# One opening stage in place of three: constants, first modulation and first norm together

### What is the reference?

```python
    c_act = jax.nn.silu(c)
    for i in range(DEPTH):
        mod = c_act @ w_ada[i] + b_ada[i]
        sh1, sc1, g1, sh2, sc2, g2 = [m[:, None, :] for m in jnp.split(mod, 6, axis=-1)]
        h = rmsnorm(x, mix_norm[i]) * (1.0 + sc1) + sh1
        ...
            y = fox_mixer(h, fox_w_in[j], fox_b_f[j], fox_q_norm[j], fox_k_norm[j], fox_w_out[j])
        ...
        x = x + g1 * y
```

### What was edited?

The three stages become one, `opening`, with one set of loads queued in the order in which they are used. x, the gain and the constants are loaded between the weight blocks. The chunks are formed in the order scale, shift, gate. The bias is no longer a ninth matmul: its row is loaded into all partitions of `mod` (128 rows of 12 KB), and VectorE adds each PSUM chunk to it, in place of ScalarE's copy. The squares, the root and the product of x with rstd and factor are done while PE forms later chunks; the shift is added after the fourth chunk. PE transposes the normed tiles after the fifth chunk and forms the sixth after that. The ring takes the room of the projection's output (`qkv`), the normed rows that of the attention's output. The loads of the next stage's first two weight pieces are issued after the last block.

```diff
--- before.py
+++ after.py
@@ -99,76 +99,120 @@
-def constants(nc, a, g):
...
-def modulation(nc, g, name, c_dram, w_dram, b_dram):
...
+def opening(nc, g, name, a, gain, ring, h, early_loads):
+    ORDER, SLOTS, SHIFT, SCALE = (2, 3, 0, 1, 4, 5), 3, 0, 1
+    w_dram = a["w_ada0"]
+    with Stage(nc, name) as s:
+        c_col, c_rep = s.sb("c_col", [P, 2, KD]), s.sb("c_rep", [P, KD, P])
+        square, gain_row, factor = s.sb("square", [P, D]), s.sb("gain_row", [P, D]), s.sb("factor", [P, D])
+        ms, mean, root, rstd = (s.sb(x, [P, TILES]) for x in ("ms", "mean", "root", "rstd"))
+        acc, pt = s.ps("acc", [P, SLOTS, BANK]), s.ps("pt", [P, 2, KD, P])
+        c_in, gain_in, bias_in, ident_in, x_in, rest_in = (s.sem(x) for x in ("c_in", "gain_in", "bias_in", "ident_in", "x_in", "rest_in"))
+        w_in = [s.sem(f"w_in{u}") for u in range(SLOTS)]
+        acted, rep, squared, summed, biased = (s.sem(x) for x in ("acted", "rep", "squared", "summed", "biased"))
+        ready, rooted, shifted, turned, kept = (s.sem(x) for x in ("ready", "rooted", "shifted", "turned", "kept"))
+        mod = g.mod[:].rearrange("p j d -> p (j d)")
+        def columns(n):
+            return mod[:, ORDER[n] * BANK:(ORDER[n] + 1) * BANK]
         with s.block() as block:
             @block.sync
             def _(sp):
+                def load(n):
+                    sp.dma_start(ring[:, n % SLOTS], w_dram[ORDER[n]]).then_inc(w_in[n % SLOTS], 16)
+                sp.dma_start(c_col[:], a["c_both"]).then_inc(c_in, 16)
+                load(0)
+                sp.dma_start(mod, a["b_ada"].partition_broadcast(P)).then_inc(bias_in, 16)
+                load(1)
+                sp.dma_start(g.x[:], a["x"].rearrange("o (t p) d -> p (o t) d", p=P)).then_inc(x_in, 16)
+                sp.dma_start(gain_row[:], gain).then_inc(gain_in, 16)
+                load(2)
+                sp.dma_start(g.ident[:], a["ident"]).then_inc(ident_in, 16)
+                sp.dma_start(g.causal[:], a["causal"]).then_inc(rest_in, 16)
+                sp.dma_start(g.iota[:], a["iota"]).then_inc(rest_in, 16)
+                for n in range(SLOTS, len(ORDER)):
+                    sp.wait_ge(summed, n - SLOTS + 1)
+                    load(n)
+                early_loads(sp)
+                sp.wait_ge(rest_in, 32)
+            @block.tensor
+            def _(pe):
+                def sum_(n):
+                    pe.wait_ge(w_in[n % SLOTS], 16 * (n // SLOTS) + 16)
+                    if n >= SLOTS:
+                        pe.wait_ge(biased, n - SLOTS + 1)
+                    for k in range(KD):
+                        last = nc.tensor.matmul(acc[:, n % SLOTS], c_rep[:, k], ring[:, n % SLOTS, k], start=(k == 0), stop=(k == KD - 1))
+                    last.then_inc(summed, 1)
+                pe.wait_ge(rep, 1)
+                for n in range(len(ORDER) - 1):
+                    sum_(n)
+                pe.wait_ge(ident_in, 16)
+                for t in range(TILES):
+                    pe.wait_ge(shifted, t + 1)
+                    if t >= 2:
+                        pe.wait_ge(kept, 2 * (t - 1))
+                    for k in range(KD):
+                        last = nc.tensor.transpose(pt[:, t % 2, k], h[:, t, k * P:(k + 1) * P], g.ident[:])
+                    last.then_inc(turned, 1)
+                sum_(len(ORDER) - 1)
             @block.scalar
             def _(act):
+                act.wait_ge(c_in, 16)
                 nc.scalar.activation(g.c_act[:], c_col[:], ACT.Silu).then_inc(acted, 1)
+                act.wait_ge(x_in, 16)
+                for t in range(TILES):
+                    if t:
+                        act.wait_ge(squared, t)
+                    nc.scalar.activation(square[:], g.x[:, t], ACT.Square, accum_out=ms[:, t:t + 1]).then_inc(squared, 1)
+                act.wait_ge(ready, 1)
+                nc.scalar.activation(root[:], mean[:], ACT.Sqrt).then_inc(rooted, 1)
+                for t in range(TILES):
+                    act.wait_ge(turned, t + 1)
+                    for half in range(2):
+                        ks = slice(half * KD // 2, (half + 1) * KD // 2)
+                        nc.scalar.copy(g.hT[:, ks, t * P:(t + 1) * P], pt[:, t % 2, ks]).then_inc(kept, 1)
             @block.vector
             def _(dve):
+                v = nc.vector
+                then = Chain(dve, s.sem("order"))
+                def add_bias(n):
+                    dve.wait_ge(bias_in, 16)
+                    dve.wait_ge(summed, n + 1)
+                    v.tensor_tensor(columns(n), acc[:, n % SLOTS], columns(n), ALU.add).then_inc(biased, 1)
                 dve.wait_ge(acted, 1)
+                v.tensor_copy(c_rep[:], g.c_act[:, 0].unsqueeze(2).to_broadcast([P, KD, P])).then_inc(rep, 1)
+                dve.wait_ge(squared, TILES)
+                then(v.tensor_scalar(mean[:], ms[:], 1.0 / D, EPS, ALU.mult, ALU.add))
+                v.tensor_scalar(mean[:], mean[:], 0.0, None, ALU.max).then_inc(ready, 1)
+                add_bias(0)
+                add_bias(1)
+                dve.wait_ge(gain_in, 16)
+                dve.wait_ge(biased, 2)
+                then(v.scalar_tensor_tensor(factor[:], g.mod[:, SCALE], 1.0, gain_row[:], ALU.add, ALU.mult))
+                dve.wait_ge(rooted, 1)
+                then(v.reciprocal(rstd[:], root[:]))
+                for t in range(TILES):
+                    then(v.scalar_tensor_tensor(h[:, t], g.x[:, t], rstd[:, t:t + 1], factor[:], ALU.mult, ALU.mult))
+                add_bias(2)
+                add_bias(3)
+                dve.wait_ge(biased, 4)
+                for t in range(TILES):
+                    v.tensor_tensor(h[:, t], h[:, t], g.mod[:, SHIFT], ALU.add).then_inc(shifted, 1)
+                add_bias(4)
+                add_bias(5)
@@ -3019,10 +3063,7 @@
-        constants(nc, a, g)
-        modulation(nc, g, "ada0", a["c_both"], a["w_ada0"], a["b_ada"])
         fox(nc, g, a)
@@ -3082,7 +3123,8 @@
                 return lambda h: part[:, :, bass.ds(h * FOX_DK, FOX_DK)]
             into = EarlyWeights(nc, "fox_in", pieces_of(a["fox_w_in"], HALF, range(KD), lambda t, c: qkv[:, t, c]), (raw[:, 0], raw[:, 1]))
-            normed(nc, g, "fox_norm", "rms", a["mix_gain"][0], early_loads=into.load)
+            ring = qkv[:].rearrange("p t n -> p (t n)").rearrange("p (u k n) -> p u k n", k=KD, n=BANK)
+            opening(nc, g, "opening", a, a["mix_gain"][0], ring, o, into.load)
             project_rows(nc, g, "fox_in", g.hT, KD, into, beside=beside)
             out_of = EarlyWeights(nc, "fox_out", pieces_of(a["fox_w_out"], HALF, range(KD)), (raw[:, 0], raw[:, 1]))
```

More of the change, by code:

```diff
@@ L99, in __call__ @@
         self.eng.wait_ge(self.sem, self.n)
-def constants(nc, a, g):
-    with Stage(nc, "const") as s:
-        loaded = s.sem("loaded")
+def opening(nc, g, name, a, gain, ring, h, early_loads):
[13 more added lines that the diff above has]
+            return mod[:, ORDER[n] * BANK:(ORDER[n] + 1) * BANK]
         with s.block() as block:
@@ L144, in _ @@
             @block.scalar
             def _(act):
-                act.wait_ge(small, 32)
+                act.wait_ge(c_in, 16)
                 nc.scalar.activation(g.c_act[:], c_col[:], ACT.Silu).then_inc(acted, 1)
[L148 to L152, removed]
+                act.wait_ge(x_in, 16)
@@ L154, in _ @@
             @block.vector
             def _(dve):
-                nc.vector.memset(ones[:], 1.0).then_inc(rep, 1)
-                dve.wait_ge(acted, 1)
[L158 to L171, removed]
+                v = nc.vector
```

### What does the profiler show before the change?

One profiled execution on the slowest core, in us unless ns is written; L12 is line 12 of the kernel. 1 busy time (PEld: TensorE's weight loads), 2 busy tenths in 40 slices (PEclk: granted clock), 3 DMA queues, 4 the chain that ended last, 5 costly groups with the idle time before them and its releaser, 6 DMA issues. The chain is left out here.

```text
span 3472.7 us, 45244 instructions
## 1 busy us (share of the span) xinstructions
PE 2983.3 (86%) x15499; PEld 2428.5 (70%) x15499; DVE 2434.2 (70%) x3981; ACT 1306.5 (38%) x2212; POOL 815.9 (23%) x603
## 2 busy tenths in 40 slices
PE   6898969996799599969679839798879999999995
PEld 2786756665677466636457738788768888888884
DVE  1675776555677665569867568798867777787777
ACT  1324524442555154412422213356523333333331
POOL 0001100130021001200022113566723343343341
PEclk9999989997899799979789969899989999999997
DMA  5681177984303699722000112353488888888884
GB/s 202 248 311 52 56 258 303 362 339 159 106 7 134 229 370 350 287 80 85 10 28 1 56 61 61 117 182 124 147 284 331 317 329 325 320 319 324 317 331 167
DMA packets 220932, 702.23 MB, mean 202 GB/s; under 512 B 21708, under 2 KB 100556, under 8 KB 201956
## 3 DMA queue, kind: packets, MB, share of 16 engines
q1 hardware_dynamic: 173832, 478.91, 38.3%
q0 software_dynamic: 46944, 221.27, 17.5%
HBM read 643.97 MB, written 56.13 MB: 202 GB/s over the span
## 5 line engine op out<-in xcount | busy, mean ns | idle before, releaser
L456 PE MATMUL peer_chunks_low<-peer_chunks_down_hi,peer_chunks_bent_hi 128*128 128x512 f32 x768 | 299.1, 389 | 2.6 <-DVE peer_chunks_bent_lo L2935 2.5
L458 PE MATMUL peer_chunks_low<-peer_chunks_down_hi,peer_chunks_bent_lo 128*128 128x512 f32 x768 | 300.5, 391 | 0.0
L457 PE MATMUL peer_chunks_low<-peer_chunks_down_lo,peer_chunks_bent_hi 128*128 128x512 f32 x768 | 300.3, 391 | 0.0
L2809 POOL DMA_INDIRECT peer_chunks_got_up<-in_peer_u_rows,peer_rows_at x128 | 201.3, 1573 | 289.7 <-DVE peer_chunks_got_up L2939 265.3
L456 PE MATMUL peer_chunks_risen<-peer_h_hi,peer_chunks_up_hi 128*128 128x384 f32 x640 | 216.0, 338 | 3.6 <-DVE peer_chunks_up_lo L2916 3.6
L458 PE MATMUL peer_chunks_risen<-peer_h_hi,peer_chunks_up_lo 128*128 128x384 f32 x640 | 215.7, 337 | 0.0
L457 PE MATMUL peer_chunks_risen<-peer_h_lo,peer_chunks_up_hi 128*128 128x384 f32 x640 | 215.4, 337 | 0.0
L2815 POOL DMA_INDIRECT peer_chunks_got_down<-in_peer_v,peer_rows_at x128 | 131.5, 1028 | 271.8 <-DVE mod L2951 265.3
L2951 DVE SCALAR_TENSOR_TENSOR mod<-peer_chunks_got_down,peer_chunks_shares,mod 128x1024 f32<-128x1024 f32 x128 | 163.7, 1279 | 5.4 <-DMA peer_chunks_got_down<-in_peer_v,peer_rows_at 1.3
L456 PEld LDWEIGHTS peer_chunks_low<-peer_chunks_down_hi,peer_chunks_bent_hi 128*128 128x128 f32 x768 | 144.3, 188 | 31.8 <-issue 3.7
L458 PEld LDWEIGHTS peer_chunks_low<-peer_chunks_down_hi,peer_chunks_bent_lo 128*128 128x128 f32 x768 | 144.1, 188 | 30.1
(11 more groups left out here) (658 smaller groups left out, 8491.9 us busy)
## 6 DMA issues: line engine op xcount, KB each, us to landing
moe_raw<-in_moe_gate_up SPq DMA_DIRECT2D x32, 2048.0 KB, 9.7
hT<-in_peer_v SPq DMA_DIRECT2D x128, 512.0 KB, 5.4
hT<-in_peer_u SPq DMA_DIRECT2D x112, 512.0 KB, 6.9
fox_o<-in_side_w SPq DMA_DIRECT2D x80, 512.0 KB, 5.8
peer_w<-peer_ahead_stage SPq DMA_DIRECT2D x24, 1024.0 KB, 7.3
peer_chunks_weights<-peer_w SPq DMA_DIRECT2D x128, 192.0 KB, 5.2
mla_o<-in_side_w SPq DMA_DIRECT2D x40, 512.0 KB, 5.3
moe_raw_dn<-in_moe_down SPq DMA_DIRECT2D x16, 1024.0 KB, 9.9
```

The lines of the kernel that those rows point to most:

```text
L456: nc.tensor.matmul(out, l_hi, r_hi, start=start, stop=False)
L457: nc.tensor.matmul(out, l_hi, r_lo, start=False, stop=False)
L458: return nc.tensor.matmul(out, l_lo, r_hi, start=False, stop=stop)
L2809: pool.indirect_dma_start(got_up[:, c % GOT], None, a["peer_u_rows"], bass.IndirectOffsetOnAxis(ap=rows_at[:, c:c + 1], axis=0)).then_inc( ...
```

### How fast was the old version?

| what | value |
|---|---|
| median of 3 runs | 3478.72 us (3469.97 to 3478.81) |
| the profiled execution: its time, and its span | 3476.24 us, 3472.7 us |
| PE, DVE, ACT, POOL busy in the whole span | 86%, 70%, 38%, 23% |
| first stage, constants and x | 0 to 10.6 us |
| second stage, modulation | 10.6 to 71.7 us |
| third stage, first norm | 71.7 to 91.4 us |
| fourth stage, fox_in, first PE work | 94.5 us |

### What was predicted before the run?

The prediction took the opening stages' turn-taking as the bound: the projection's stage would begin near 63 us instead of 91.48, 28 us earlier, plus perhaps one or two from the clock, giving 3449 us, range 3440 to 3458.

### What happened to the run time?

Change in run time: -1.0%.

| what | before | after |
|---|---|---|
| median | 3478.76 us (3469.97 to 3480.91, 4 runs) | 3443.04 us (3435.67 to 3445.34, 4 runs) |
| ratio to before | | 0.9899, 95% interval 0.988 to 0.9919 |
| profiled execution, span | 3476.24 us, 3472.7 us | 3445.34 us, 3443.4 us |
| projection's stage begins | 91.48 us | 63.70 us |

The account below looks back on a forecast made before the run.

Parts of the forecast that it names:

- Start of TensorE near 9 us: Opening stage: first weight block issued at about 1.3 us, landing 7.6 us later, so PE starts near 9.
- First sum 10.1 us: Opening stage: the first sum takes 10.1 us, later ones 7.1, with about 6.9 between starts without the bias row.
- About a microsecond of stall before the third sum: Opening stage: some 10 MB at 434 GB/s is done near 27 us; PE wants it at 26.
- The strongest case against the forecast: Opening stage: loads starve PE, its clock is halved, five later sums cost 34 us more, giving 3485 us; no separate chance.
- Transposes 5 to 8 us: Opening stage: four transposed tiles add 5 to 8 us, at 1.97 each or by ScalarE's copies.
- near 63: End of opening stage: the next stage begins near 63 us, 28 us earlier than 91.48.
- near 48: Opening stage: five sums end near 48 us, with VectorE's norm work fitting beside them.
- a change of stage of 1.1 us in place of 1.5: End of opening stage: the last bias add and the change of stage together take 1.5 us.
- One or two us from the clock in the next stage: Projection's stage: PE arrives from steady work, not a clock granted at 0.57, which may give back one or two us.
- The rest left as it is, almost one for one: After 91.48 us: the following 3387 us stay unchanged, so moving that start moves the end almost one for one.
- The centre, 3449: Whole kernel: predicted time 3449 us, range 3440 to 3458; chance 0.95 of faster by over 0.3%.

### Why was the prediction right, and where its terms were off?

**Main cause, shown.** In the three opening stages the engines took turns; as one stage they end 27.8 us earlier (63.70 against 91.48 us), and the median fell by 35.7 us to 3443.04, inside the forecast range of 3440 to 3458. The largest part is the norm taken beside the sums: with squares, scale, shift and transposes put behind the sums, all loads left as they were, the next stage began at 78.31 us, 14.6 later, and the kernel took 3458.13 us.

**The other two parts, and what ate them.** Of two kernels that both lack the 1.5 MB load of bias rows, the one with six bias matmuls ended the stage at 66.06 us, the one with no bias at 58.01: 8.05 us for these matmuls and what goes with them. TensorE starts 10.07 us earlier than before. But the queue takes back 5.69 us, measured by leaving the bias load out (58.01 against 63.70). So 14.6 + 8.05 + 10.07 - 5.69 = 27.0 of the 27.8 us; that these parts add up is an account, not a measurement of its own. Undone alone, the bias move is worth 2.36 us (with the bias matmuls back the stage ended at 66.06) and the early start 4.0 (with the constants and x loaded in a stage of their own it ended at 67.70), since undoing either also frees the queue.

**Start of TensorE near 9 us:** right, 9.00. **First sum 10.1 us:** 9.0, as the load that waits for its end was issued at 18.01; a second trace of the same kernel has 9.9 (9.30 to 19.16), so this is chance.

**About a microsecond of stall before the third sum: the term that was mis-sized.** The forecast let the queue deliver near 27 us and TensorE ask at 26. TensorE asked at 24.85, and the block landed at 29.00. The 2.0 us of later landing cost time; the 1.15 us of earlier asking only made the stall look longer. The forecast counted blocks of 2048 KB as 2 MB. From 9.00 us on, 1536 + 2048 + 2048 + 512 + 2048 KB had to come, 8.39 MB; at the 434 GB/s of the forecast that ends at 28.3 us, and at the 419 measured it took 20.0 us, to 29.00. The stall was 4.15 us, and its second price was left out of the stage's sum: the clock, granted at full until 29.8 us, stood at 0.61 on average over the 4 us from 29 on, and three sums took 1.8 us too long. The Trainium skill describes this in "TensorE: Matmul & The Clock Gate", section "HAM oscillation — how this bites in real kernels": waits for loads between groups of matmuls send the clock down, and the next group starts slow. The trace agrees, though here the clock fell only when TensorE was at work again. The strongest case against the forecast, in which every later sum ran at half clock, came true for part of one sum only.

**Transposes 5 to 8 us:** 4.2 (51.41 to 55.58). TensorE came to them with its clock at full, where the old third stage had 0.57, and 16 records took 1.91 us against 1.97 for 8. That the stage ended at 63.70 against "near 63" is partly luck: the fifth sum ended at 51.41 and not near 48, and the short transposes and a change of stage of 1.1 us in place of 1.5 paid most of it back. The short first sum paid nothing, since the third sum had to wait for its block. In the second trace, with a longer slow clock, the stage ended at 65.24.

**One or two us from the clock in the next stage:** right at the low end for its beginning. Its matmuls ahead of the gate projection took 13.15 us (66.75 to 79.90) against 14.13 (94.53 to 108.66). The steady work gave less than it might: TensorE stood idle for 4.1 us at the change of stage, began at full clock, and then had it at half from 67.4 to 70.8 us.

**The rest left as it is, almost one for one:** true of everything behind the projection's stage. From its last matmuls to the store's issue passed 3202.5 us before and 3205.5 after. The projection's own stage, though, got 4 to 5 us shorter: 171.4 and 171.3 us in two traces of the kernel before, 166.9 and 166.2 in two of the changed kernel, and 165.4 to 168.1 in all six traces of kernels with the opening stage. These are the stretches of that stage before and after (length, busy us of PE, PEld, DVE, ACT, POOL, granted clock, DMA share, GB/s):

```profile
91.48:262.90 171.42, 153.55 (x1166) 146.46 (x1167) 122.56 (x104) 55.49 (x84) 0.00 (x0) 0.95 0.78 283
...
63.70:230.60 166.90, 150.12 (x1165) 142.82 (x1166) 122.57 (x104) 55.45 (x84) 0.00 (x0) 0.98 0.78 291
```

For the same matmuls TensorE was busy 3.4 us less, at a mean clock of 0.98 against 0.95; the second traces have 151.0 against 155.1 us, at 0.97 against 0.94. So most of the 4 to 5 us is the clock over the whole stage, of which the forecast had seen only the first us. The rest is shorter waits of TensorE for its split weights: 12.8 against 13.9 us, and 11.1 against 12.2. It is not the clock alone, for the kernel with the norm behind the sums entered this stage with a slow clock and still took 167.8, with 152.0 us busy and 11.9 of such waits. Why the clock fell less often and the waits were shorter stays open; the instructions of that stage are the same.

**The centre, 3449, was 6 us high.** The forecast gain was 29.7 us. The medians fell by 35.7, but the spans of the two traces differ by 29.3 (3472.7 and 3443.4): 27.8 in the opening stage and 4.5 in the projection's, less 3.0 behind it. What the medians have beyond that is spread: a later comparison of the same two kernels gave 3474.95 and 3447.89 us, 27.1 apart. The forecast called the 9 us over which the runs before lay most of its range; they are half of its 18.

### What carries over to other kernels?

When stages that take turns are merged, make two lists, one of TensorE's work and one of the bytes queued ahead of each weight block, in MB of 10^6 bytes; the later of the two at each block sets the pace. Each part taken off TensorE is then worth its length only until the queue is the later one: here 8 us of bias matmuls came down to 2.4, because 1.5 MB of replicated bias rows stood ahead of the blocks. Work of other engines that needs no more loads keeps most of its value: of the old norm stage's 19.7 us, 14.6 were gained, and the transposes stayed with TensorE.

### What did the runs show of the hardware?

**The loads landed in the order of their issue.** In the changed kernel the bias rows landed at 12.7 us, x at 22.8, the gain row at 24.0 and the identity at 29.2. x was issued at 2.62 us and landed 20.2 us later; without the 1.5 MB load ahead of it, its first use began at 18.86 instead of 22.80 us, 3.9 earlier. The Trainium skill says in "DMA: Bandwidth & Descriptors", section "Two DMAs through the same engine are not ordered", that descriptors within one queue of one DMA engine start in order, though only the semaphore tells what has landed; the trace agrees with the first half. SyncE's own issue also stood still: the tenth of its issues, a 64 KB load, began at 5.53 us and lasted 9.67, while the same one took 0.49 us without the bias load in the queue (the changed kernel first):

```profile
5.53 9.67 SPq L138 DMA_DIRECT2D iota<-in_iota  x1
```

```profile
5.09 0.49 SPq L137 DMA_DIRECT2D iota<-in_iota  x1
```

**A clock that comes back late cost more than the queue took from the whole opening.** The scan of the hybrid block has the same instructions in every kernel. The clock fell before it and returned at different times. Stretches of the changed kernel, then of the one with the bias matmuls back (columns as above):

```profile
1723.00:1733.00 10.00, 7.51 (x36) 6.65 (x37) 1.11 (x2) 0.36 (x2) 3.50 (x6) 0.67 0.71 238
1733.00:1743.00 10.00, 10.00 (x57) 7.14 (x55) 5.69 (x12) 2.30 (x11) 2.15 (x2) 1.00 0.00 0
```

```profile
1723.00:1733.00 10.00, 6.42 (x24) 5.58 (x24) 0.56 (x1) 0.84 (x2) 3.49 (x6) 0.50 0.67 235
1733.00:1743.00 10.00, 10.00 (x33) 7.85 (x32) 2.67 (x6) 1.46 (x7) 0.00 (x0) 0.50 0.01 2
1743.00:1753.00 10.00, 10.00 (x31) 6.74 (x31) 3.57 (x8) 0.96 (x6) 2.14 (x2) 0.50 0.00 0
```

PE reads 10.00 busy of 10 in both, but starts 33 matmuls instead of 57. From the last matmul on an expert's first weight piece to the first of the hybrid block's output projection passed 483.3 to 483.8 us in five of eight traces, and 490.0, 491.6 and 496.6 in the others: 6.5 to 13 us more, in kernels with either opening. The queue took 5.69 us from the opening. This is one reason why a time here moves by several us with no change of code, and why differences of a few us were read from the stage and not from the total.
